# A hybrid delta-rule and sliding-window layer on eight cores: places of a table for its steps, and scores with full-height products

### Which function is being tuned?

```python
h = rms_norm(x, norm1_w[l]) * (1.0 + scale1) + shift1
proj = h @ w_in[l]
gq, gk, gv, gz, ga, gb, sq, sk, sv = jnp.split(proj, split_points, axis=-1)

qkv = jax.nn.silu(causal_depthwise_conv(jnp.concatenate([gq, gk, gv], axis=-1), conv_w[l]))
...   # 8 heads of 64: q, k unit norm, beta = sigmoid(gb), log decay g
o_g = gated_delta_rule_chunked(q_g, k_g, v_g, g, beta)      # chunks of 64 tokens, a state of 64x64 per head
o_g = rms_norm(o_g, gdn_norm_w[l]) * jax.nn.silu(heads(gz))

q_s = rms_norm(heads(sq), q_norm_w[l])                      # 8 query heads, 2 KV heads, window 128
k_s = rms_norm(heads(sk), k_norm_w[l])
o_s = sliding_window_attention(q_s, k_s, v_s, sinks[l])     # softmax of q k / 8 - slope * distance, and a sink
mixed = jnp.concatenate([o_g, o_s], axis=-1) @ w_out[l]
x = x + gate1 * mixed
h2 = rms_norm(x, norm2_w[l]) * (1.0 + scale2) + shift2
x = x + gate2 * ((jax.nn.silu(h2 @ w_gate[l]) * (h2 @ w_up[l])) @ w_down[l])
```

### What does the change do?

Two things change.

*The order.* The rules for positions and `TAIL` are replaced by a table. `PLACE` has for each kind of step (and its sub-index) four numbers: for odd and even slots, each for n under 13 and from 13 on. A step of slot n stands at n plus this number, which may be under 0 or over 1, and the whole list is sorted at once, so that slots overlap. `OUT_PLACE` places each wo, bq, bx and bT by itself, from 30.80 to 34.04. The steps are the same, and there are as many.

*The scores.* `qkT` gives way to `kTs` (keys, all 128 partitions, two buffers) and `qTs` (128 x 512, one per KV head, one buffer each), which holds the queries of its KV head in that head's 64 partitions and zeros in the others; the zeros are written once at the start (two memsets, so that all wait for 13 of `s_init`). The score product then uses all 128 partitions. ACT copies the queries of head 0, waits for `s_q1`, and copies the keys; VectorE copies the queries of head 1 and raises `s_q1`; PE waits for it before the score product.

```diff
-    def add(pos, *step):
-        out.append((pos, len(out), step))
+    def add(*step):
+        out.append((n + PLACE[(step[0],) + step[2:]][(0 if odd else 1) + (2 if n >= 13 else 0)], n, len(out), step))
...
-        add(0.05, "nq", t)
-        add(late(0.15, 0.62), "nr", t)
+        add("nq", t)
+        add("nr", t)
...
+PLACE = {
...
+    ('dS', 0): (0.6076, 0.1353, 0.2566, 0.5623), ('dS', 1): (0.7792, 0.6036, 0.7501, 0.7736), ('flip',): (None, None, None, 0.8674),
...
+OUT_PLACE = {
+    "wo": (30.8048, 31.3252, 31.5046, 31.5797, 31.6792, 31.7188, 31.9466, 32.1760, 32.2488, 32.3277, 32.7996, 33.0075, 33.2462, 33.4843, 33.5568, 33.6913),
...
-    return [s for _, _, s in sorted(out)]
+    return out
...
-    out = []
+    placed = []
     for n in range(-5, NTILE + 2):
-        out += slot_steps(n)
-    for t in range(18):
-        b = [("wo", t), ("bq", t)] if t < 16 else []
...
+        placed += slot_steps(n)
+    for kind, places in OUT_PLACE.items():
+        placed += [(at, 30, 0, (kind, t)) for t, at in enumerate(places)]
+    out = [p[3] for p in sorted(placed)]
...
-        qkT = [alloc(sA, [128, 640], BF16) for i in range(2)]
+        kTs = [alloc(sA, [128, 128], BF16) for i in range(2)]
+
+        qTs = [alloc(sA, [128, 512], BF16) for i in range(2)]
...
                 elif st == "sc":
                     kvh, kb = s[2], s[3]
-                    R = PAR[kvh]
...
                     bank_read(("sw5", n))
-                    mm(pt[:, :], qkT[(n + 1 + kb) % 2][R, 512:640], qkT[n % 2][R, 0:512], False, True).then_inc(filled, 1)
+                    e.wait_ge(s_q1, n + 1)
+                    mm(pt[:, :], kTs[(n + 1 + kb) % 2][:, :], qTs[kvh][:, :], False, True).then_inc(filled, 1)
...
                 elif st == "sw5":
                     _, pb, freed = have(s)
-                    q0 = 0 if n >= 0 else 512
-                    act(qkT[n % 2][:, q0:640], pb[:, q0:640], AF.Copy).then_inc(freed, 1)
+                    if n >= 0:
+                        act(qTs[0][RA, :], pb[RA, 0:512], AF.Copy)
+                        e.wait_ge(s_q1, n + 1)
+                    act(kTs[n % 2][:, :], pb[:, 512:640], AF.Copy).then_inc(freed, 1)
...
+            for i in range(2):
+                e.memset(qTs[i][:], 0.0).then_inc(s_init, 1)
...
+                elif st == "sw5" and n >= 0:
+                    b, j = plan[s]
+                    e.wait_ge(full_[b], j + 1)
+                    e.tensor_copy(qTs[1][RB, :], psb[b][RB, 0:512]).then_inc(s_q1, 1)
```

More of the change, by code:

```diff
@@ L54, in slot_steps @@
     if 0 <= t < NTILE:
-        add(0.05, "nq", t)
-        add(late(0.15, 0.62), "nr", t)
-        add(late(0.2, 0.66), "nx", t)
-        add(late(0.3, 0.72), "nT", t)
+        add("nq", t)
+        add("nr", t)
+        add("nx", t)
+        add("nT", t)
     p = (n + 3) // 2 if odd else (n + 2) // 2
@@ L71, in slot_steps @@
             for i, cc in enumerate(ccs):
-                add(0.4 * i / len(ccs), "cv", p, cc)
+                add("cv", p, cc)
             if full:
                 for j in range(4):
-                    add(0.4 + 0.03 * j, "z", p, j)
-            add(0.4 * (len(ccs) - 3) / len(ccs), "sq", p)
-            add(0.53, "ab", p)
-            add(0.56, "sm1", p)
-            add(0.6, "sm2", p)
-            add(0.66, "sm3", p)
-            add(0.74, "sm4", p)
-            add(0.8, "sm5", p)
+                    add("z", p, j)
+            add("sq", p)
+            add("ab", p)
+            add("sm1", p)
+            add("sm2", p)
+            add("sm3", p)
+            add("sm4", p)
+            add("sm5", p)
     t = n + 1
     if 0 <= t < NTILE:
-        add(late(0.0, 0.45), "Z", t)
-        add(late(0.12, 0.5), "kvT", t)
-        add(late(0.2, 0.6), "E", t)
-        add(late(0.32, 0.68), "KK", t)
+        add("Z", t)
+        add("kvT", t)
+        add("E", t)
+        add("KK", t)
         if t >= 16:
-            add(late(0.4, 0.74), "QK", t)
-        add(late(0.5, 0.78), "W0", t)
-        add(late(0.7, 0.9), "T0", t)
+            add("QK", t)
+        add("W0", t)
+        add("T0", t)
     t = n
@@ L95, in slot_steps @@
         for lv in range(1, 6):
[L96 to L97 removed]
+            add("p1", t, lv)
+            add("p2", t, lv)
     t = n - 1
@@ L100, in slot_steps @@
         for c in range(2):
-            add(0.04 + 0.46 * c, "kS", t, c)
-            add(0.18 + 0.46 * c, "Wr", t, c)
-            add(0.32 + 0.46 * c, "dS", t, c)
+            add("kS", t, c)
+            add("Wr", t, c)
+            add("dS", t, c)
             if t >= 16:
-                add(0.36 + 0.46 * c, "o2", t, c)
+                add("o2", t, c)
         if t == 15:
-            add(0.9, "flip")
+            add("flip")
     t = n - 2
     if 16 <= t < NTILE:
-        add(0.06, "osq", t)
-        add(0.12, "ored", t)
-        add(late(0.2, 0.6), "ro", t)
-        add(late(0.28, 0.66), "on", t)
-        add(late(0.4, 0.74), "oT", t)
+        add("osq", t)
+        add("ored", t)
+        add("ro", t)
+        add("on", t)
+        add("oT", t)
     t = n + 3
```

32 lines of the change are left out of this document (12 added, 20 removed), and 29 rows, old and new, of tables (OUT_PLACE, PLACE).

### What did one profiled run look like?

How to read it: one execution, slowest core, us unless ns; L and a number is a source line. 1 busy time by engine, 2 the same in 40 slices (tenths; PEclk the granted TensorE clock), 3 DMA queues, 4 the chain that set the end, 5 groups by cost and what they waited for, 6 DMA issues and landing times.

```text
span 1643.0 us, 46692 instructions; the slowest of 8 cores (1622.4 to 1643.0 us)
## 1 busy us (share of the span) xinstructions
PE 1387.0 (84%) x18220; PEld 860.6 (52%) x18345; DVE 753.3 (46%) x1623; ACT 589.0 (36%) x1477; POOL 99.5 (6%) x125
## 2 busy tenths in 40 slices
PE   2578888889988888888888886676789999999998
PEld 0345666666666666565656564443334444444443
DVE  4135566665555555554655557565312212222222
ACT  1543445545555555454554441134411010110110
POOL 3011000000000000000000014001241000000000
PEclk8787789988979788797979795688999999999999
DMA  9996401000000000000000019234997201101102
GB/s 165 179 162 109 81 29 42 29 28 26 18 19 11 28 16 15 15 15 15 16 15 3 2 44 198 84 136 153 188 127 77 90 1 39 64 1 65 39 1 77
DMA packets 86961, 99.50 MB, mean 61 GB/s; under 512 B 51552, under 2 KB 67168, under 8 KB 86752
## 3 DMA queue, kind: packets, MB, share of 16 engines
q0 software_dynamic: 67344, 36.37, 18.8%
q1 hardware_dynamic: 19408, 60.13, 11.1%
HBM read 115.03 MB, written 17.83 MB: 81 GB/s over the span
## 4 chain that ended last, share of the span: by engine, by line
PE 65%; DVE 11%; DMA 10%; issue 8%; ACT 5%; DVEq 0%; POOL 0%; ACTq 0%; SPq 0%; POOLq 0%
PE ps L882 14%; PE ps L650 10%; PE ps L892 9%; DMA arena<-w_gate 6%; PE ps L667 4%; PE ps L738 3%; PE ps L754 3%; DMA arena<-w_ada 2%; PE ps L752 2%; PE ps L852 2%; PE ps L811 2%; PE ps L707 2%; DVE arena L1209 2%; DMA arena<-b_ada_b 2%; PE ps L831 1%
## 5 line engine op out<-in xcount | busy, mean ns | idle before, releaser
L882 PE MATMUL ps<-arena 128*128 128x512 bf16 x1379 | 308.6, 383 | 10.6 <-DMA arena<-w_gate 6.7
L882 PEld LDWEIGHTS ps<-arena 128*128 128x128 bf16 x1408 | 137.8, 98 | 180.7 <-issue 20.1
L650 PE MATMUL ps<-arena 128*128 128x256 bf16 x1536 | 221.8, 296 | 3.8 <-ACT arena L932 3.8
L1041 ACT ACTIVATE arena<-ps 128x512 f32<-128x512 f32 x88 | 52.6, 598 | 374.7 <-PE ps L882 374.7
L1328 DVE TENSOR_TENSOR arena<-arena,ps 128x512 bf16<-128x512 f32 x88 | 60.5, 688 | 255.3 <-PE ps L882 251.4
L650 PEld LDWEIGHTS ps<-arena 128*128 128x128 bf16 x1536 | 149.8, 105 | 40.3 <-issue 12.9
L892 PE MATMUL ps<-arena 128*128 128x512 bf16 x690 | 151.9, 379 | 0.7
L1209 DVE TENSOR_TENSOR arena<-arena,ps 128x512 bf16<-128x512 bf16 x128 | 87.5, 684 | 64.8 <-PE ps L754 64.3
L1200 DVE TENSOR_TENSOR arena<-ps,arena 128x256 bf16<-128x256 f32 x160 | 67.5, 422 | 105.6 <-PE ps L738 104.7
L754 PE MATMUL ps<-arena 64*64 64x32 bf16 x2560 | 106.6, 188 | 10.0 <-DVE arena L1200 7.0
L937 ACT ACTIVATE arena<-ps 128x256 bf16<-128x256 f32 x160 | 62.1, 391 | 147.0 <-PE ps L650 135.4
(11 more groups left out here) (174 smaller groups left out, 1931.5 us busy)
## 6 DMA issues: line engine op xcount, KB each, us to landing
arena<-xo SPq DMA_DIRECT2D x32, 512.0 KB, 3.7
arena<-w_ada POOLq DMA_DIRECT2D x12, 1024.0 KB, 20.5
arena<-xp SPq DMA_DIRECT2D x16, 512.0 KB, 6.7
x_rows<-arena SPq DMA_DIRECT2D x16, 512.0 KB, 2.9
arena<-x_rows SPq DMA_DIRECT2D x16, 512.0 KB, 3.3
y<-arena SPq DMA_DIRECT2D x16, 512.0 KB, 2.6
arena<-w_down POOLq DMA_DIRECT2D x22, 256.0 KB, 23.4
arena<-w_gate POOLq DMA_DIRECT2D x22, 256.0 KB, 16.4
```

Of the source, the lines that this page charges most:

```text
L650: ins = mm(pt[:, 0:256], win3[:, kc, c0:c0 + 128], hT3[n % 2][:, kc, :], kc == 0, kc == 7)
L882: ins = e.matmul(pt[:, :], lhsT=blocks[k][:, kc, :], rhs=h2T3[:, kc, t0:t0 + 512], start=kc == 0, stop=kc == 7)
```

### How long did it take before?

| | us |
|---|---|
| median of 3 runs (lowest, highest) | 1641.88 (1639.93, 1654.86) |
| the profiled execution: time | 1644.52 |
| the profiled execution: span of core 0, the slowest | 1643.0 |
| spans of the eight cores | 1622.4 to 1643.0 |
| PE busy (share of the span) | 1387.0 (84%) |
| VectorE busy | 753.3 (46%) |
| ScalarE busy | 589.0 (36%) |
| GpSimd busy | 99.5 (6%) |

### Faster or slower?

The edit saved 9.5% of the run time.

The changed kernel is faster: its time against that of the kernel before is 0.9052 (95% interval 0.8973 to 0.9131). Its profiled execution took 1490.30 us, against 1644.52 us. (Of its four runs, two had one die at a lower clock, 1538 and 1601 us; they lift the median of all four to 1514.37 us, and runs in this state are compared nowhere here, which leaves e5_oldfirst and e6_o2 one run each.) I had forecast 1526 us, between 1485 and 1585.

The account below looks back on a forecast made before the run. TensorE was taken as the bound, losing time to waits and a low clock. Second half -83, first half -5, start 0, tail -31 gave -119 us: 1644.5 to 1526 us, range 1485 to 1585 us.

Parts of the forecast that it names:

- rival 5: Whole kernel, better than forecast: drains 12 us, clock 44 us, first half 20 us; 1492 us; chance 0.10.
- The three waits, 52.5 us: Second half, seven pairs: TensorE's waits at o2 (23.7 us), sw5 (20.0 us) and soT (8.8 us) go.
- The drains, 6 us: Second half: full-height scores remove half of 12.3 us idle "at issue" ahead of the score product.
- The clock, 31 us: Second half: TensorE's work in 145 us at the low clock shrinks by a quarter if it stays at full level.
- That the clock stays up: Second half: granted clock over 0.95, with sw5's wait gone and projection, conv and gate products between scores and recurrence.
- The copies, 4 us: Second half: first score product waits for three copies instead of one, about 0.5 us on 7 blocks, a cost.
- nearer p2, 2.5 us: Second half: one p2 in every second tile stands nearer its p1, 7 cases at 0.35 us, a cost.
- The first half, -5 us: First half of the tiles: a gain of 5 us, bounds -25 and +20.
- The tail, -31 us: Release of w_out to release of w_gate: 134 us against 164.8, TensorE waiting for weights; bounds -45 and -10.
- The FFN, 0: From the release of w_gate to the end: 498.4 us stay as they are.
- Rival 2: ScalarE or VectorE takes the place of the waits: about +38 and 15 us of lost clock, 1579 us; chance 0.12.
- the table loads: ScalarE: two more loads of 1283 ns per pair, hidden unless an awaited evacuation stands behind; 18 us for all 14.

Follow-up runs that it names:

- e5_oldfirst: Changed kernel with the old positions for all slots under 13 (first half of the tiles); 1511.41 us in one run.
- e6_o2: Changed kernel with o2 put directly behind dS of the same chunk in all second-half slots; 1551.81 us in one run.
- e12_o2: Kernel before, with only o2 moved ahead of dS of the same chunk in the second half; 0.9821 of the kernel before.
- e1_order: Changed kernel's new order with the old 64-row scores and copies; 0.9082 of the kernel before.
- e2_scores: Kernel before's old order with the new full-height scores and their copies; 0.9987 of the kernel before.
- e3_fill: Kernel before, with 13 extra products on TensorE ahead of sw5 in every second attention block; 0.9927 of the kernel before.
- e4_stall: Changed kernel with sw1 to sw4 moved late in slots with conv and gates, so that sw5 waits again; 0.9405 of the kernel before.
- e8_wdown: Changed kernel with the 22 loads of w_down issued behind the scaling of w_out; 0.9074 of the kernel before.
- e10_early2: Changed kernel with w_down loaded behind w_out's scaling and output projections up to 0.3 slot earlier; 0.9215 of the kernel before, median 1512.80 us.

### Why was the prediction right, and where not?

The range held, the sign and the place were right, but the time came out 36 us under the 1526, at the 1492 of rival 5: two of its three causes came, and larger (54.6 us by the clock for 44, 33.1 us in the first half for 20), and the third, the drains, did not exist.

- *The three waits, 52.5 us.* Right: 51.4 us on core 1 went. For o2's, e12_o2 and e6_o2 show that it is worth itself or more; those of sw5 and soT were not priced apart.
- *The drains, 6 us.* Failed. "I take half" of 12.3 us that existed only as missing records of core 0. The scores at full height bring nothing that can be measured (e1_order, e2_scores). Core 1 would have shown it.
- *The clock, 31 us.* The mechanism was right (0.87 to 1.00), the term was mis-sized: the busy time fell by 59.3 us on core 1, 4.7 of it by the scores (e1_order), so 54.6 by order and clock. The step that failed is "I take 0.75", from the mean time of one instruction. Products overlap: what counts is how long a group of them takes. Timeline of TensorE before, core 1, two groups of eight products of the projection, alike in shape, at the low and at the full level:

```profile
697.20 1.92 PE L650 MATMUL ps<-arena 128*128 128x256 bf16 x8
...
702.66 1.04 PE L650 MATMUL ps<-arena 128*128 128x256 bf16 x8
```

1.92 and 1.04 us, 0.54, where one product's mean gives 0.65. The pair's low stretch on core 1:

```profile
683.00:700.10 17.10, 15.39 (x215) 10.21 (x213) 9.61 (x29) 8.19 (x19) 0.00 (x0) 0.50 0.10 33
```

PE is busy 0.90 of it; the 14.55 us of the earlier trace rows lack two bias products. At 0.87 some 26% of the 511 us, 133 us, are at the low level, so I estimate 120 us of busy time there, and 54.6 of them are 0.46: what the eight products save too.
- *That the clock stays up.* Right, and of the two conditions that I named, the wait gone and the projection, conv and gate products spread among scores and recurrence, neither was enough alone: e3_fill shows that without this wait the level still falls, and e4_stall that with it, in the new order, it falls for 6.8 us instead of 17. What of the new order keeps the level up stays open beyond that. I also wrote that the stretch of the earlier trace rows agrees with activity releasing the level. It does not: PE was busy for most of it, and the level stayed low.
- *The copies, 4 us, and nearer p2, 2.5 us.* Right: 4.2 us in 7 blocks and 3.2 us in 7 cases. VectorE's copy takes less than the row that I took for it (689 ns); lines of VectorE after, core 1:

```profile
L1332 DVE COPY arena<-ps 64x512 bf16<-64x512 bf16 x14 | 6.0, 428 | 1.4 <-PE ps L855 1.0
```

- *The first half, -5 us.* Failed: -33.1 us on core 1, beyond the bound of -25. The step was "some of these pieces stand further apart and about as many nearer". A count of pieces is not a sum of what each lacks: 19.5 us of idle time went, 7.8 of it at p1 (15.4 to 7.6), 5.2 at p2 (7.0 to 1.8) and 3.8 at the copy of ab; 13.6 us of busy time went with the clock (0.87 to 0.94). e5_oldfirst puts 23 us on the new places of slots under 13; the rest was not traced.
- *Last mark to the release.* Not in the sum: +7.6 us, since the last gate product, behind which w_out is now released, stands later in its pair; 7.7 us more of PE's work lie in this stretch (18.76 to 26.50), so it is work moved.
- *The tail, -31 us.* The numbers met (134.1 us against 134; 54.8 and 79.3 against 51.8 and 82), the reason "PE will wait there for the weights" did not, so the first of the two met by luck. The weights come 4.2 us ahead of the first wo, and e8_wdown brings them sooner for nothing. What binds instead is not shown: e10_early2 fits the recurrence, and in the changed kernel 6.2 us of PE's idle time lie behind the held VectorE operation.
- *The FFN, 0.* Right: -1.4 us.
- *Rival 2 and the table loads.* The waits of the seven pairs on ScalarE make some 7 us; the loads, and a drain at them, were not priced apart.

### What carries over to other kernels?

Price a low clock by the time of a group of products at either level, not by one product's duration, and look both at what stands still ahead of a fall and at what runs behind it. Read a trace on a core whose count of instructions fits the program before "idle at issue" becomes a term. Taking a wait from the engine that sets the time was worth its own length here (o2's, 22.8 us for 25.4), while feeding that engine earlier with other work lengthened the tail by some 20 us.

### What did the hardware show that I had not expected?

The clock came back 5.1 us after a wait of 5.0 us where a group of 128x256 products followed closely, and only 17 us after a wait of 2.96 us where scores and recurrence came first (e4_stall, and the kernel before); during those 17 us PE was busy for 90% of the time. And VectorE, while GpSimd scaled in the tail, took 6.19 us for an operation of 128x8 that takes 0.17 us elsewhere; sixteen short GpSimd operations back to back held another to the end of their run (4.54 us for 0.42), while two operations that take an operand from PSUM went through at their usual time.
